# Eight experts in one stream: next expert's tokens gathered in mid-expert, its first products in the last chunk's step

## Chip, cores, metric

One core of a Trainium2 chip runs the kernel. The metric is device time in microseconds, the median of the runs. TensorE multiplies (weights are loaded into it, columns stream through), ScalarE and VectorE work element by element, GpSimd and SyncE mostly issue DMAs here, and 16 DMA engines move data between HBM and SBUF. Engines run side by side and wait for one another by semaphores.

## The reference

Four residual layers over 256 tokens of width 1024: differential attention, a dense SwiGLU, chunked attention, and a SwiGLU with 8 experts of which each token uses two. Then a last RMSNorm. The change touches the experts alone:

```python
def moe_swiglu(h, router, w_gate_up, w_down):
    ...
    logits = (hf @ router).astype(jnp.float32)
    top_vals, top_idx = lax.top_k(logits, TOP_K)
    gates = jax.nn.softmax(top_vals, axis=-1)
    ...
    for e in range(N_EXPERTS):
        y = y + combine[:, e:e + 1] * swiglu(hf, w_gate_up[e], w_down[e])
    return y.reshape(B, S, D)
```

An expert's hidden width is 3584. All is float32.

## The kernel before

**Products.** Float32 is split in two parts that TensorE takes in one pass each: hi (rounded) and lo (the rest). Each product becomes three (`mm3`, L757 to L759): hi by hi, hi by lo, lo by hi.

**Units.** Weights come in units of 1 MiB, [128, 2048]. SyncE loads a unit into one of 6 raw buffers (`load`, L286, issue at L292) as soon as VectorE is done with what the buffer held (`lo_ready`). ScalarE writes its hi part (`hi`, L479, ACTIVATE at L484) into one of 3 buffers as soon as TensorE has used what that held (`units_used`). VectorE subtracts for the lo part (`lo`, L1184, op at L1187). TensorE waits for `lo_ready` ahead of each unit's products (`unit`, L761).

**Experts.** An expert takes only its own tokens, at most 128 slots. Its hidden width is cut in 7 chunks of 512; a chunk has 2 units of gate, 2 of up, 2 of down, each unit 12 of the single products, so 72 per chunk. Chunk c+1's gate and up run while chunk c is split, in this order on TensorE (`chunk`, L1143): gate of c+1; 4 transposes of chunk c's activations (`expert_transpose`, L1063, op at L1067); up of c+1; down of c (`expert_down`, L1070). Beside it ScalarE makes silu of the gate (L655) and the hi part of the transposed activations (aT_hi, L659); VectorE multiplies gate by up (L1503) and makes their lo part (aT_lo, L1507). I call one turn of this a step.

**The border between two experts.** The loop over chunks ends with chunk 5 (`expert`, L1106). Then TensorE transposes chunk 6, gathers the next expert's tokens (`gather_rows`, L1026: it waits for the rows that SyncE loaded from `x_rows` into `one_row`, a part of the tile qk, and transposes them in 8 pieces, L1032), and runs down of chunk 6. The next expert starts with gate and up of its chunk 0, then its first step. The gathered tokens are split by ScalarE (`gather_hi`, L665) and VectorE (`gather_lo`, L1496) into the first half of hT_hi and hT_lo: `hT_hi[:, k, 0:SLOTS]`. The other half, slots 128 to 255, is used only at the kernel's end (`y_hi`, `y_lo`).

**Results.** An expert's result stands in two PSUM banks that the next expert's first down overwrites. ScalarE copies it (`y_copy`, L674, op at L679) after two units of the next expert; TensorE's first down waits for that (`y_ok`). GpSimd stores it (L461). During the last expert GpSimd fetches all results by token (L466, from `y_rows` into qk) and VectorE adds them (`add_rows`, L1544).

Every engine's program is written out by hand, so its order is the order in the code; the loops over experts and chunks are loops on each engine.

Of the kernel before, what the change touches and what calls it, by code (L numbers as in the profile page):

```python
# [36 lines left out]
P = 128  # L37
# [27 lines left out]
NO_SLOT = 1000.0  # L65
ROWS = 2 * SLOTS


# [58 lines left out]
def build_trunk(nc, a, out):  # L127
    with ExitStack() as ctx:
# [156 lines left out]
        def _(sp):  # L285
# [38 lines left out]

            def load_units(e, blk, rows=None):
                load_expert(At(U_MOE, blk), e, 0)
                with sp.Fori(0, N_ECH - 1) as c:
                    load_expert(At(U_MOE + 4, blk + c), e, c + 1)
                    load_expert_down(At(U_MOE + 8, blk + c), e, c)
                if rows is not None:  # L330

                    sp.wait_ge(rows_out, 16 * 2 * TT)
                    sp.wait_ge(ga_mm, rows * 2)
                    sp.dma_start(one_row, bass.AP(x_rows[:].tensor, rows * (ROWS * D), [[D, P], [1, D]])
                                 ).then_inc(rows_ld, 16)
                load_expert_down(At(U_MOE + E_UNITS - 2, blk), e, N_ECH - 1)

            def load_experts():
                with sp.Fori(0, N_EXPERTS - 1) as e:
                    load_units(e, e * N_ECH, e + 1)  # L340
                load_units(N_EXPERTS - 1, (N_EXPERTS - 1) * N_ECH)

            def load_again():
                with sp.Fori(0, N_EXPERTS) as e:
                    load_units(e, e * N_ECH + N_EXPERTS * N_ECH)

# [125 lines left out]
        def _(act):  # L472
# [187 lines left out]

            def gather_hi(g):
                for half in range(2):
                    act.wait_ge(ga_mm, g * 2 + (half + 1))
                    k = slice(4 * half, 4 * half + 4)
                    act.activation(hT_hi[:, k, 0:SLOTS], gathered[:, k], ACT.Copy).then_inc(ga_hi_ok, 1)  # L665

# [15 lines left out]
            def put_copy(n):  # L682

                act.wait_ge(put_mm, n)
                act.activation(put[:], ps[:, 2, 0:SEQ], ACT.Copy).then_inc(put_ok, 1)

            def chunks(blk):
                with act.Fori(0, N_ECH - 1) as c:
                    u = At(U_MOE + 4, blk + c)
                    for j in range(1, 4):  # L690
                        hi(u + j)
                    expert_silu(blk + c + 1, u + 1)
                    expert_aT(blk + c)
                    for j in range(4, 7):
                        hi(u + j)
                hi(At(U_MOE + E_UNITS - 1, blk))
                expert_aT(blk + (N_ECH - 1))

            def expert(e, first=False, last=False):
                blk = e * N_ECH  # L700
                if not first:
                    hi(At(U_MOE, blk))
                    hi(At(U_MOE + 1, blk))
                    y_copy(e, At(U_MOE - 1, blk))
                    hi(At(U_MOE + 2, blk))
                hi(At(U_MOE + 3, blk))
                expert_silu(blk, At(U_MOE + 1, blk))
                hi(At(U_MOE + 4, blk))
                if first:
                    put_copy(1)  # L710
                chunks(blk)
                if not last:
                    gather_hi(e + 1)

            def experts():
                gather_hi(0)
                expert(0, first=True)
                with act.Fori(1, N_EXPERTS - 1) as e:
# [35 lines left out]
        def _(pe):  # L754
# [295 lines left out]

            def gate_or_up(at, bank, g=None):

                for kh in range(2):
                    if g is not None:
                        pe.wait_ge(ga_lo_ok, g * 2 + (kh + 1))
                    h, l = unit(at + kh, 4)
                    for k in range(4):
                        kk = 4 * kh + k
                        mm = mm3(ps[:, bank, :], hT_hi[:, kk, 0:SLOTS], hT_lo[:, kk, 0:SLOTS], h[:, k, :], l[:, k, :],
                                 kk == 0, kk == KT - 1)  # L1060
                    mm.then_inc(units_used, 1)
# [43 lines left out]

            def expert(e, first=False, last=False):  # L1106
                blk = e * N_ECH
                pe.wait_ge(esilu_ok, blk)
                gate_or_up(At(U_MOE, blk), 0, e)
                if first:  # L1110
                    pe.wait_ge(take_ok, 2)
                    put_transpose()
                pe.wait_ge(ea_ok, blk)
                gate_or_up(At(U_MOE + 2, blk), 1)

                if first:
                    pe.wait_ge(put_ok, 1)
                else:
                    pe.wait_ge(y_ok, e)
                chunks(blk)  # L1120
                expert_transpose(blk + (N_ECH - 1))
                if not last:
# [30 lines left out]
            def experts():  # L1153
                gather(1, fresh=True)
                expert(0, first=True)
                with pe.Fori(1, N_EXPERTS - 1) as e:
                    expert(e)
                expert(N_EXPERTS - 1, last=True)
                scatter(1)
# [15 lines left out]
        def _(dve):  # L1175
# [315 lines left out]

            def gather_lo(g):
                for half in range(2):
                    dve.wait_ge(ga_hi_ok, g * 2 + (half + 1))
                    k = slice(4 * half, 4 * half + 4)
                    dve.tensor_tensor(hT_lo[:, k, 0:SLOTS], gathered[:, k], hT_hi[:, k, 0:SLOTS].bitcast(F32),  # L1496
                                      ALU.subtract).then_inc(ga_lo_ok, 1)
# [51 lines left out]

            def chunk(blk, c):  # L1550
                u = At(U_MOE + 4, blk + c)
                for j in range(1, 4):
                    lo(u + j)
                expert_aT(blk + c)
                for j in range(4, 6):
                    lo(u + j)
                expert_a(blk + c + 1, u + 3)
                lo(u + 6)

            def expert(e, first=False, last=False):  # L1560
                blk = e * N_ECH
                if not first:
                    for j in range(3):
                        lo(At(U_MOE + j, blk))
                lo(At(U_MOE + 3, blk))
                if first:
                    places()
                lo(At(U_MOE + 4, blk))
                expert_a(blk, At(U_MOE + 3, blk))
                if last:  # L1570
                    for c in range(N_ECH - 1):
                        chunk(blk, c)
                        if c >= 2:
                            add_rows(*divmod(c - 2, TT))
                else:
                    with dve.Fori(0, N_ECH - 1) as c:
                        chunk(blk, c)
                lo(At(U_MOE + E_UNITS - 1, blk))
                expert_aT(blk + (N_ECH - 1))
                if not last:  # L1580
                    gather_lo(e + 1)

            def experts():
                gather_lo(0)
                take_tokens(0, N_EXPERTS - 1)
                expert(0, first=True)
                with dve.Fori(1, N_EXPERTS - 1) as e:
                    expert(e)
                expert(N_EXPERTS - 1, last=True)
                y_low(1)  # L1590
                add_back(1, N_EXPERTS - 1)
                dve.wait_ge(back_ok, 1)

            def expert_again(e, first):
                blk = e * N_ECH + N_EXPERTS * N_ECH
                for j in range(2):
                    lo(At(U_MOE + j, blk))
                if not first:
                    y_low(e + 1)
                for j in range(2, 4):  # L1600
                    lo(At(U_MOE + j, blk))
                if not first:
                    add_back(e + 1, e - 1)
                dve.wait_ge(put_mm, e + 2)
                take_tokens(1, e + 1)
                lo(At(U_MOE + 4, blk))
                expert_a(blk, At(U_MOE + 3, blk))
                with dve.Fori(0, N_ECH - 1) as c:
                    chunk(blk, c)
# [52 lines left out]
```

## Time and profile before

| | us |
|---|---|
| median of 3 runs | 1472.4 (1472.39 to 1472.48) |
| the profiled execution, its own time | 1471.34 |
| its span, first to last instruction | 1469.4 |
| TensorE busy (products) | 1408.7, 96% |
| VectorE busy | 1111.1, 76% |
| ScalarE busy | 939.8, 64% |
| one expert (626.16 to 746.88) | 120.72 |
| one step within it | 16.81 |

The experts run from about 484 us to the end. In a table of stretches the mean clock is the share of full speed that TensorE was granted. In an order of time each row has its start, its length, the engine, the line of the kernel, what it writes and reads, and in brackets how long the engine stood idle before it and what ended that. PEld is TensorE's loading of weights, which runs ahead of its products; SPq is SyncE's queue.

### The profile page before, as it was taken

The numbers are of one execution on the slowest core, as the hardware profiler recorded it, in microseconds if no ns is written. First come the engines' busy times: TensorE is split into PE (matmuls) and PEld (weight loads), VectorE is DVE, ScalarE is ACT, GpSimd is POOL, SyncE is SP. The second block draws the span as 40 slices with busy tenths as digits, with TensorE's granted clock in tenths as the row PEclk, the third lists the DMA queues.
The fourth block names the chain that finished last, engine by engine and source line by source line (L and its number), as shares of the span: only waits on it lengthen the run. The fifth ranks groups of instructions, "written<-read, shape, count | busy, mean of one in ns | idle before, by whom it ended". The sixth has DMA issues, their size and how long they took to land.

```text
span 1469.4 us, 20430 instructions
## 1 busy us (share of the span) xinstructions
PE 1408.7 (96%) x7366; PEld 1200.8 (82%) x7366; DVE 1111.1 (76%) x923; ACT 939.8 (64%) x863; POOL 60.4 (4%) x73
## 2 busy tenths in 40 slices
PE   7979999999988999999999999999999999999995
PEld 7958999999977788788888888878878888887884
DVE  5557454446457788888888888888888888888996
ACT  4356433434275577777777777777777777777773
POOL 2001100000011300000000000000000000002000
PEclk9999999999999899999999999999999999999998
DMA  9906676754524599999999999999999999999991
GB/s 351 343 28 201 217 241 230 264 177 159 185 65 165 198 396 396 376 365 376 385 364 373 388 357 374 383 370 381 366 372 375 367 390 356 387 386 370 395 396 68
DMA packets 200490, 453.27 MB, mean 308 GB/s; under 512 B 7473, under 2 KB 30194, under 8 KB 200450
## 3 DMA queue, kind: packets, MB, share of 16 engines
q1 hardware_dynamic: 193104, 426.27, 79.6%
q0 software_dynamic: 7136, 26.37, 4.9%
q8 instruction: 26, 0.43, 0.1%
q10 hardware_dynamic: 210, 0.08, 0.0%
q14 instruction: 14, 0.11, 0.0%
HBM read 432.25 MB, written 20.45 MB: 308 GB/s over the span
## 4 chain that ended last, share of the span: by engine, by line
PE 69%; issue 18%; DVE 3%; ACT 2%; POOL 1%; DMA 0%; DVEq 0%; POOLq 0%; ACTq 0%
PE ps L757 22%; PE ps L759 22%; PE ps L758 22%; DVE w_lo L1187 2%; PE ps L1067 1%; ACT w_hi L484 1%; POOL qk L466 1%; PE ps L1047 0%; ACT s L537 0%; PE ps L777 0%; PE ps L968 0%; DMA y_rows<-v 0%; PE ps L906 0%; DVE aT_lo L1507 0%; DVE x L1346 0%
## 5 line engine op out<-in xcount | busy, mean ns | idle before, releaser
L1187 DVE TENSOR_TENSOR w_lo<-raw,w_hi 128x2048 fp32r<-128x2048 f32 x400 | 911.2, 2294 | 212.6 <-ACT w_hi L484 212.1
L484 ACT ACTIVATE w_hi<-raw 128x2048 fp32r<-128x2048 f32 x400 | 766.7, 1919 | 295.4 <-PE ps L759 287.9
L757 PE MATMUL ps<-w_hi,hT_hi 128*128 128x512 f32 (+1 forms) x1376 | 508.2, 369 | 4.6 <-DVE w_lo L1187 3.1
L759 PE MATMUL ps<-w_hi,hT_lo 128*128 128x512 f32 (+1 forms) x1376 | 500.3, 364 | 0.0
L758 PE MATMUL ps<-w_lo,hT_hi 128*128 128x512 f32 (+1 forms) x1376 | 500.2, 364 | 0.0
L757 PEld LDWEIGHTS ps<-w_hi,hT_hi 128*128 128x128 f32 x1376 | 260.9, 190 | 49.3 <-DVE w_lo L1187 8.7
L759 PEld LDWEIGHTS ps<-w_hi,hT_lo 128*128 128x128 f32 x1376 | 260.8, 190 | 41.5
L758 PEld LDWEIGHTS ps<-w_lo,hT_hi 128*128 128x128 f32 x1376 | 261.2, 190 | 38.3
L757 PE MATMUL ps<-w_hi,aT_hi 128*128 128x512 f32 x536 | 209.7, 391 | 10.9 <-DVE aT_lo L1507 9.4
L758 PE MATMUL ps<-w_lo,aT_hi 128*128 128x512 f32 x536 | 208.7, 389 | 0.0
L759 PE MATMUL ps<-w_hi,aT_lo 128*128 128x512 f32 x536 | 208.7, 389 | 0.0
L757 PEld LDWEIGHTS ps<-w_hi,aT_hi 128*128 128x128 f32 x536 | 100.7, 188 | 33.2 <-DVE w_lo L1187 7.3
L759 PEld LDWEIGHTS ps<-w_hi,aT_lo 128*128 128x128 f32 x536 | 100.6, 188 | 21.1
L758 PEld LDWEIGHTS ps<-w_lo,aT_hi 128*128 128x128 f32 x536 | 100.7, 188 | 20.2
L757 PE MATMUL ps<-hT_hi,w_hi 128*128 128x256 f32 x256 | 73.4, 287 | 2.0 <-DVE hT_lo L1255 2.0
L758 PE MATMUL ps<-hT_lo,w_hi 128*128 128x256 f32 x256 | 73.2, 286 | 0.0
L759 PE MATMUL ps<-hT_hi,w_lo 128*128 128x256 f32 x256 | 73.1, 286 | 0.0
L655 ACT ACTIVATE ff<-ps 128x512 f32<-128x512 f32 x56 | 33.5, 599 | 53.1 <-PE ps L759 53.1
L757 PEld LDWEIGHTS ps<-hT_hi,w_hi 128*128 128x128 f32 x256 | 49.8, 195 | 2.1 <-DVE w_lo L1352 2.1
L759 PEld LDWEIGHTS ps<-hT_hi,w_lo 128*128 128x128 f32 x256 | 49.9, 195 | 0.0
L758 PEld LDWEIGHTS ps<-hT_lo,w_hi 128*128 128x128 f32 x256 | 49.8, 195 | 0.0
L1274 DVE CUSTOM_DVE_ANT_0 s<-ps,strip 128x256 f32<-128x256 f32 (+1 forms) x64 | 19.1, 354 | 36.7 <-PE ps L871 26.2
(183 smaller groups left out, 716.5 us busy)
## 6 DMA issues: line engine op xcount, KB each, us to landing
raw<-in_moe_w_gate_up SPq DMA_DIRECT2D x224, 1024.0 KB, 7.5
raw<-in_moe_w_down SPq DMA_DIRECT2D x112, 1024.0 KB, 7.3
raw<-in_dense_w_gate_up SPq DMA_DIRECT2D x22, 1024.0 KB, 5.3
raw<-in_chunk_w_qkv SPq DMA_DIRECT2D x12, 1024.0 KB, 5.0
raw<-in_diff_w_qkv SPq DMA_DIRECT2D x11, 1024.0 KB, 14.8
raw<-in_dense_w_down SPq DMA_DIRECT2D x11, 1024.0 KB, 4.8
y_rows<-qk POOLq DMA_DIRECT2D x9, 512.0 KB, 5.8
raw<-in_diff_w_o SPq DMA_DIRECT2D x4, 1024.0 KB, 12.2
```

The costliest lines, as they stand in the source:

```text
L466: pool.indirect_dma_start(y_back[:, j, t], None, y_rows[:, :], bass.IndirectOffsetOnAxis(row_at[:, j, t:t + 1], 0)).then_inc(y_ld, 16)
L484: act.activation(w_hi[:, at.split, :], raw[:, at.raw, :], ACT.Copy).then_inc(hi_ready, 1)
L655: act.activation(ff[:], ps[:, 0, :], ACT.Silu).then_inc(esilu_ok, 1)
L757: pe.matmul(o, hi_a, hi_b, start=start, stop=False)
L758: pe.matmul(o, hi_a, lo_b, start=False, stop=False)
L759: return pe.matmul(o, lo_a, hi_b, start=False, stop=stop)
L1067: last = pe.transpose(ps[:, 4, f * P:(f + 1) * P], ffa[:, f * P:(f + 1) * P], ident)
L1187: dve.tensor_tensor(w_lo[:, at.split, :], raw[:, at.raw, :], w_hi[:, at.split, :].bitcast(F32), ALU.subtract).then_inc(lo_ready, 1)
L1274: last = dve.tensor_tensor_reduce(s[:, b, m, lo_:lo_ + w], ps[:, 2 * b + m, lo_:lo_ + w], strip[:, head, 256 - w:256], -SCALE, -NEG_INF / ...
```

## The change

The 7 steps of an expert become alike. Its last step now holds gate and up of the next expert's chunk 0 in the place of the next chunk's (`ff_step`), so that units are loaded, split and used in that order: 4 of the next expert's units ahead of the last 2 of this one. For that the next expert's tokens are there earlier: SyncE loads their rows after the loads of step 2, TensorE transposes them between steps 2 and 3 (`GATHER_STEP = 3`), ScalarE and VectorE split them within step 3, into the half of hT_hi and hT_lo that the running expert does not use (`side`, which alternates; hence the loops now take two experts at a turn). `y_copy` moves to the expert's first step, between its second and third unit. The opening of expert 0, the end of expert 7 and the path for experts with over 128 tokens stay as they were.

TensorE's part of the diff:

```diff
-            def expert(e, first=False, last=False):
+            def ff_step(q, side, gathered_of=None, y_free=None, opens=False, ends=False):
+
+                u = At(U_MOE + 4, q)
+                pe.wait_ge(esilu_ok, q + 1)
+                gate_or_up(u, 0, gathered_of, side)
+                expert_transpose(q)
+                pe.wait_ge(ea_ok, q + 1)
+                gate_or_up(u + 2, 1, None, side)
+                if y_free is not None:
+                    pe.wait_ge(y_ok, y_free)
+                expert_down(q, u + 4, opens, ends)
+
+            def expert(e, side, first=False):
                 blk = e * N_ECH
...
-                chunks(blk)
-                expert_transpose(blk + (N_ECH - 1))
-                if not last:
-                    gather_rows(e + 1)
-                expert_down(blk + (N_ECH - 1), At(U_MOE + E_UNITS - 2, blk), False, True)
+                ff_step(blk, side, None, None if first else e, opens=True)
+                with pe.Fori(1, GATHER_STEP) as c:
+                    ff_step(blk + c, side)
+                gather_rows(e + 1)
+                with pe.Fori(GATHER_STEP, N_ECH - 1) as c:
+                    ff_step(blk + c, side)
+                ff_step(blk + (N_ECH - 1), 1 - side, e + 1, ends=True)
...
-                expert(0, first=True)
-                with pe.Fori(1, N_EXPERTS - 1) as e:
-                    expert(e)
-                expert(N_EXPERTS - 1, last=True)
+                gate_or_up(At(U_MOE), 0, 0)
+                pe.wait_ge(take_ok, 2)
+                put_transpose()
+                gate_or_up(At(U_MOE + 2), 1)
+                pe.wait_ge(put_ok, 1)
+                expert(0, 0, first=True)
+                with pe.Fori(0, (N_EXPERTS - 2) // 2) as i:
+                    expert(i * 2 + 1, 1)
+                    expert(i * 2 + 2, 0)
```

ScalarE's and VectorE's steps, and SyncE's loads:

```diff
+            def ff_step(q, y_of=None, gathers=None):
+                u = At(U_MOE + 4, q)
+                hi(u + 1)
+                if y_of is not None:
+                    y_copy(y_of, u + -1)
+                hi(u + 2)
+                if gathers is not None:
+                    gather_hi(*gathers)
+                hi(u + 3)
+                expert_silu(q + 1, u + 1)
+                expert_aT(q)
+                for j in range(4, 7):
+                    hi(u + j)
...
+            def ff_step(q, gathers=None):
+                u = At(U_MOE + 4, q)
                 for j in range(1, 4):
                     lo(u + j)
-                expert_aT(blk + c)
+                expert_aT(q)
+                if gathers is not None:
+                    gather_lo(*gathers)
                 for j in range(4, 6):
                     lo(u + j)
...
+            def load_experts():
+                load_expert(At(U_MOE), 0, 0)
+                with sp.Fori(0, N_EXPERTS - 1) as e:
+                    blk = e * N_ECH
+                    with sp.Fori(0, GATHER_STEP) as c:
+                        load_step(e, c, blk)
+                    load_rows(e + 1)
+                    with sp.Fori(GATHER_STEP, N_ECH - 1) as c:
+                        load_step(e, c, blk)
+                    load_expert(At(U_MOE + 4, blk + (N_ECH - 1)), e + 1, 0)
+                    load_expert_down(At(U_MOE + 8, blk + (N_ECH - 1)), e, N_ECH - 1)
```

TensorE's program at the border, before, from the end of the loop over chunks (ps is PSUM, pT holds a chunk's activations, qk the rows, cst the unit matrix):

```order
L1103 COMPARE_AND_BRANCH
L1064 REGISTER_ALU
L1065 REGISTER_ALU [waits ea_ok]
L1067 MATMUL ps<-cst,pT 128x128 [waits eT_lo_ok]
L1067 MATMUL ps<-cst,pT 128x128 x3
L1029 ISA
L1032 MATMUL ps<-cst,qk 128x128 [waits rows_ld]
L1032 MATMUL ps<-cst,qk 128x128 x7
L763 REGISTER_ALU [waits eT_lo_ok]
L757 MATMUL ps<-w_hi,aT_hi 128x512 [waits lo_ready]
```

The chunk's transposes, the gather's and the down follow each other with no product between. After, the gather stands alone, at the end of the loop over steps 1 and 2:

```order
L1149 COMPARE_AND_BRANCH
L1056 ISA
L1059 MATMUL ps<-cst,qk 128x128 [waits rows_ld]
L1059 MATMUL ps<-cst,qk 128x128 x7
L1152 UNCONDITIONAL_BRANCH
L1152 ISA
L790 ISA [waits esilu_ok]
L784 MATMUL ps<-w_hi,hT_hi 128x512 [waits lo_ready]
```

It moved ahead of step 3's gate, and no transposes of a chunk stand beside it. VectorE's program at the same border before, from the last unit of the expert (w_lo) on:

```order
L1187 TENSOR_TENSOR w_lo<-raw,w_hi 128x2048 [waits hi_ready]
L1506 REGISTER_ALU
L1507 TENSOR_TENSOR aT_lo<-ps,aT_hi 128x512 [waits eT_hi_ok]
L1494 ISA
L1496 TENSOR_TENSOR hT_lo<-ps,hT_hi 128x4x128 [waits ga_hi_ok]
L1494 REGISTER_ALU
L1496 TENSOR_TENSOR hT_lo<-ps,hT_hi 128x4x128 [waits ga_hi_ok]
L1587 REGISTER_ALU
L1587 COMPARE_AND_BRANCH
```

And after, in step 3:

```order
L1549 TENSOR_TENSOR aT_lo<-ps,aT_hi 128x512 [waits eT_hi_ok]
L1536 ISA
L1538 TENSOR_TENSOR hT_lo<-ps,hT_hi 128x4x128 [waits ga_hi_ok]
L1536 REGISTER_ALU
L1538 TENSOR_TENSOR hT_lo<-ps,hT_hi 128x4x128 [waits ga_hi_ok]
L1227 REGISTER_ALU
L1228 TENSOR_TENSOR w_lo<-raw,w_hi 128x2048 [waits hi_ready]
```

The two token copies moved from the expert's end to between a chunk's aT_lo and the w_lo of the same chunk's down.

## Rows read from the trace of the kernel before

**Rows 1.** The page: busy us (share of the span) xinstructions.

```profile
PE 1408.7 (96%) x7366; PEld 1200.8 (82%) x7366; DVE 1111.1 (76%) x923; ACT 939.8 (64%) x863; POOL 60.4 (4%) x73
```

**Rows 2.** Stretches: length; busy PE, PEld, DVE, ACT, POOL; clock; DMA share; GB/s.

```profile
642.97:659.78 16.81, 16.81 (x79) 13.91 (x77) 14.77 (x9) 12.50 (x8) 0.00 (x0) 1.00 1.02 366
626.16:746.88 120.72, 119.31 (x543) 98.11 (x541) 104.53 (x59) 89.28 (x60) 0.56 (x1) 1.00 1.01 372
1347.73:1364.53 16.80, 16.80 (x77) 13.88 (x77) 14.36 (x9) 11.76 (x8) 0.26 (x1) 1.00 1.04 399
```

**Rows 3.** The chain that ended last: start, us, what.

```profile
1072.31 0.44 PE ps L1067 x4
...
1109.00 0.44 PE ps L1067 x4
1125.81 0.44 PE ps L1067 x4
```

**Rows 4.** Order of time at a border; brackets: idle before, and releaser.

```profile
1083.84 0.91 PEld L1032 LDWEIGHTS ps<-cst,qk 128*128 128x128 f32 x8
1085.15 0.68 DVE L1507 TENSOR_TENSOR aT_lo<-ps,aT_hi 128x512 fp32r<-128x512 f32 x1
1085.76 1.28 DVE L1496 TENSOR_TENSOR hT_lo<-ps,hT_hi 128x512 fp32r<-128x512 f32 x2
1085.97 0.49 PE L757 MATMUL ps<-w_hi,aT_hi 128*128 128x512 f32 x1 [0.98 <-DVE aT_lo L1507]
...
1105.98 0.50 PE L757 MATMUL ps<-w_hi,hT_hi 128*128 128x512 f32 x1 [0.42 <-DVE w_lo L1187]
```

**Rows 5.** Order of time in the step before that border.

```profile
1072.15 0.60 PE L1067 MATMUL ps<-cst,pT 128*128 128x128 f32 x4
1072.50 0.48 PE L757 MATMUL ps<-w_hi,hT_hi 128*128 128x512 f32 x1
1073.78 0.68 DVE L1507 TENSOR_TENSOR aT_lo<-ps,aT_hi 128x512 fp32r<-128x512 f32 x1
1075.35 4.49 DVE L1187 TENSOR_TENSOR w_lo<-raw,w_hi 128x2048 fp32r<-128x2048 f32 x2 [0.88 <-ACT w_hi L484]
1077.85 0.19 PEld L757 LDWEIGHTS ps<-w_hi,aT_hi 128*128 128x128 f32 x1
```

**Rows 6.** Order of time after the border, around the copy of the result.

```profile
1091.84 1.09 ACT L679 ACTIVATE v<-ps 128x512 f32<-128x512 f32 x2 [0.88 <-PE ps L759]
1094.76 4.50 DVE L1187 TENSOR_TENSOR w_lo<-raw,w_hi 128x2048 fp32r<-128x2048 f32 x2 [1.48 <-ACT w_hi L484]
1097.11 0.50 PE L757 MATMUL ps<-w_hi,hT_hi 128*128 128x512 f32 x1
```

**Rows 7.** Order of time on SyncE's queue: issues of weight loads.

```profile
527.84 2.50 SPq L292 DMA_DIRECT2D raw<-in_moe_w_down  x2
...
648.54 2.50 SPq L292 DMA_DIRECT2D raw<-in_moe_w_down  x2
```

**Rows 8.** Order of time on GpSimd: the last issue of the scattered rows.

```profile
505.71 1.90 POOL L456 DMA_INDIRECT x_rows<-xn,row_at  x1 [0.30 <-issue]
```

**Rows 9.** DMA issues: what, queue, count, KB each, median us to landing.

```profile
raw<-in_moe_w_gate_up SPq DMA_DIRECT2D x224, 1024.0 KB, 7.5
...
qk<-x_rows SPq DMA_DIRECT2D x7, 512.0 KB, 7.3
...
x_rows<-xn,row_at POOLq DMA_INDIRECT x4, 8.6
```

**Rows 10.** The weight loads of line L292 from 1340 us on.

```profile
DMA to landing us min/median/max: 7.8/10.6/13.3
```

**Rows 11.** Waits of the kernel: us in total, times, longest.

```profile
ACT w_hi L484 <- DMA raw<-in_moe_w_gate_up: 3.9, 4, 1.5
```

**Rows 12.** TensorE's branches: min/median/max ns, first and last start.

```profile
L1156 PEldq COMPARE_BRANCH  x6: 76/208/208, 725.5 to 1329.0; - x6
...
L1170 PEldq COMPARE_BRANCH  x1: 3344/3344/3344, 1457.4 to 1457.4; - x1
```

More of the change, by code:

```diff
@@ L338, in load_experts, with load_step, load_rows @@
[L338 to L341, printed above, removed]
+            def load_step(e, c, blk):
+                load_expert(At(U_MOE + 4, blk + c), e, c + 1)
+                load_expert_down(At(U_MOE + 8, blk + c), e, c)
+            def load_rows(e):
+                sp.wait_ge(rows_out, 16 * 2 * TT)
+                sp.wait_ge(ga_mm, e * 2)
+                sp.dma_start(one_row, bass.AP(x_rows[:].tensor, e * (ROWS * D), [[D, P], [1, D]])).then_inc(rows_ld, 16)
@@ L700, in expert @@
                 blk = e * N_ECH
[L701 to L710, printed above, removed]
-                chunks(blk)
-                if not last:
-                    gather_hi(e + 1)
+                ff_step(blk, None if first else e)
@@ L1104, in chunks, with expert @@
                     chunk(blk, c, False)
[L1106 to L1124 removed]
+            def ff_step(q, side, gathered_of=None, y_free=None, opens=False, ends=False):
[8 more added lines that the diff above has]
+                expert_down(q, u + 4, opens, ends)
+            def expert(e, side, first=False):
+                blk = e * N_ECH
+                ff_step(blk, side, None, None if first else e, opens=True)
[5 more added lines that the diff above has]
+                ff_step(blk + (N_ECH - 1), 1 - side, e + 1, ends=True)
             def expert_again(e, first):
@@ L1548, in add_rows, with expert @@
                                          ALU.mult, ALU.add)
-            def chunk(blk, c):
-                u = At(U_MOE + 4, blk + c)
+            def ff_step(q, gathers=None):
+                u = At(U_MOE + 4, q)
                 for j in range(1, 4):
                     lo(u + j)
-                expert_aT(blk + c)
+                expert_aT(q)
+                if gathers is not None:
+                    gather_lo(*gathers)
                 for j in range(4, 6):
                     lo(u + j)
-                expert_a(blk + c + 1, u + 3)
+                expert_a(q + 1, u + 3)
                 lo(u + 6)
-            def expert(e, first=False, last=False):
+            def expert(e, side):
                 blk = e * N_ECH
[L1562 to L1581, printed above, removed]
+                with dve.Fori(0, GATHER_STEP) as c:
+                    ff_step(blk + c)
+                ff_step(blk + GATHER_STEP, (e + 1, 1 - side))
+                with dve.Fori(GATHER_STEP + 1, N_ECH) as c:
+                    ff_step(blk + c)
             def experts():
@@ L1585, in experts @@
                 take_tokens(0, N_EXPERTS - 1)
[L1586 to L1589, printed above, removed]
+                lo(At(U_MOE + 3))
+                places()
+                lo(At(U_MOE + 4))
+                expert_a(0, At(U_MOE + 3))
+                expert(0, 0)
+                with dve.Fori(0, (N_EXPERTS - 2) // 2) as i:
+                    expert(i * 2 + 1, 1)
+                    expert(i * 2 + 2, 0)
+                blk = (N_EXPERTS - 1) * N_ECH
+                for c in range(N_ECH - 1):
+                    ff_step(blk + c)
+                    if c >= 2:
+                        add_rows(*divmod(c - 2, TT))
+                lo(At(U_MOE + 5, blk + N_ECH - 1))
+                expert_aT(blk + N_ECH - 1)
                 y_low(1)
```

73 lines of the change are left out of this document (45 added, 28 removed).

## The prediction, written before the changed kernel ran

> **What bounds the kernel now.** I read the page first for the busiest engine, then the stretches, the chain of work that ended last, and last the order of time around one border between two experts. On the page TensorE is busy for 1408.7 us of a span of 1469.4 [rows 1]. The table of stretches says why: within an expert's chunks TensorE is busy in every microsecond (16.81 of 16.81), at a granted clock of 1.00, with VectorE busy 14.77 and ScalarE 12.50 [rows 2]. So inside an expert TensorE's own rhythm is the limit: 72 products and 4 transposes every 16.81 us. The chain shows the same rhythm by its transposes: 1109.00 to 1125.81 in mid-expert [rows 3].
>
> At a border the rhythm breaks. From the transposes of chunk 5 of one expert (1072.31) to those of chunk 0 of the next (1109.00) are 36.69 us [rows 3], in which TensorE does two chunks' products. Two chunks in mid-expert take 2 x 16.81 = 33.62. The border so costs 3.07 us. A whole expert agrees: 120.72 - 7 x 16.81 = 3.05 [rows 2]. I take 3.05; there are seven such borders, with the same spacing in the chain each time.
>
> Of these, 0.91 us is work: the eight transposes that turn the next expert's tokens (L1032, [rows 4]). The rest, 3.05 - 0.91 = 2.14, is waiting. Its parts can be seen in the order of time: TensorE stands idle 0.98 before the first product of the last chunk's down, because the transposed activations have only just been split (aT_lo at 1085.15, product at 1085.97), and 0.42 at 1105.98, because VectorE's w_lo is late [rows 4]; the remainder is slower restarts and one more short delay. The cause of the largest part: in mid-expert the up of the next chunk, 1072.50 to 1077.85, lies between a chunk's transposes and its down [rows 5] and hides the splitting; at the border only the eight transposes do.
>
> **The change, part by part.** *First products moved up.* The last step of an expert now holds gate and up of the next expert's chunk 0 where other steps hold those of the next chunk. It is a step like any other, so its 2.14 us of waiting should go; what remains late next is nothing but TensorE itself, at 16.81 us a step.
>
> *The gather moved to mid-expert.* The eight transposes stay: 0.91 us per expert, now ahead of step 3, on the path. TensorE's sequencer waits there for the load of the rows (rows_ld), with all its products behind. The load is issued by SyncE right behind the loads of step 2, whose last two in expert 1 go out from 648.54 [rows 7]. Step 2 itself can only start behind its loads, and step 3 comes 16.81 us after it, so the rows have some 17 us at least to land, and need 7.3 [rows 9]. On SyncE's queue the load stands ahead of step 3's loads and waits for two things: an earlier gather, an expert back, and the scattered rows, whose last issue was at 505.71 with 8.6 to land, about 516, before step 2's loads of expert 0 end at about 530 [rows 7 to 9]. Both cost nothing.
>
> *The token copies on ScalarE and VectorE.* ScalarE's two copies fall where it waits anyway for TensorE's next unit. VectorE's two (hT_lo, 1.28 together [rows 4]) now stand between aT_lo and the w_lo of the down's first unit. In mid-expert that place has some room: aT_lo starts at 1073.78, w_lo at 1075.35 [rows 5]. With the spacing of the border (0.61 from aT_lo to hT_lo, then 1.28 [rows 4]) w_lo could start at 1073.78 + 0.61 + 1.28 = 1075.67, that is 0.32 late or a little less, since one starts before the other's end. The first of its two (4.49 together) ends at about 1077.6 today, and TensorE loads the weights for its products at 1077.85 [rows 5]. So 0.2 of the 0.32 is covered and 0.1 is paid, per expert; its bounds are 0 and 0.32.
>
> *The copy of the last expert's result* (y_copy, 1.09 on ScalarE) keeps its place, between the second and third unit of a step. Today it holds w_lo back to 1094.76, which (4.50 for two) ends at about 1097.0, and TensorE's up starts at 1097.11, some 0.1 late [rows 6]. In the new step four transposes lie between gate and up, 0.35 from the first of them to the next product (1072.15 to 1072.50, [rows 5]), and cover that. I cost it at nothing; without the cover it is 0.1 to 0.2.
>
> *The weights' stream.* A border lets the loads catch up for 3 us, and that goes. An expert moves 42 MiB of weights and 1 MiB of rows, 45.1 MB; in 118.7 us this is 380 GB/s, against 372 now; the trace holds 399 in a stretch of the last expert [rows 2]. Loads land in 7.5 us in the median [rows 9], and ScalarE never waits for them but in the last expert, where four loads of 0.5 MB come on top: landing 10.6, worst 13.3 [rows 10], and ScalarE waits four times, 3.9 in sum [rows 11], while TensorE keeps its step. Without the border's relief just before I allow 0.3 there, between 0 and the longest wait, 1.5.
>
> **The sum.** Per border 3.05 - 0.91 - 0.10 = 2.04; seven make 14.3; less 0.3 is 14.0. The profiled execution took 1471.34 for a span of 1469.4; so 1457.3 for its like. The median is 1472.4, 1.1 more than the profiled one: **1458.4 us**.
>
> **The rivals.**
> *TensorE's code no longer stays.* The loop over experts was one expert long: 236 products with a weight load each and some 34 other instructions, about 506. It is now two experts long: 624 products, about 1340 instructions. Today's branch back, at L1156, takes 0.208; the one branch far forward over code that never ran, at L1170, takes 3.344 [rows 12]. If the longer loop is not kept, each of its two taken branches back costs 3.3 or, with the weights' stream under way, perhaps half as much again: 7 to 10 in all, 1465 to 1468. For it speaks that no loop of this length runs in this trace; against it, that a loop of about 506 costs nothing visible.
> The Trainium skill (Runtime: NRT & Kernel Launch, section Instruction fetch mechanics) says that a branch whose target is outside the loaded window stalls for a fetch, and gives TensorE a store of 2048 instructions, but also speaks of a window of two blocks of 256. By the first the new loop fits and the time is 1458; by the second it does not. Today's loop is of about the size of that smaller window, so its short branches do not decide between the two.
>
> *The shortage moves to mid-expert.* VectorE's two copies cost more than 0.1, or the delay does not die out within the step, since VectorE is busy 14.8 of 16.8 and would have 16.1. At 0.5 to 1.2 per expert instead of 0.1 that is 1461 to 1466.
>
> *Nothing comes of it.* If the stream of weights is the true limit and TensorE's full rows only hide it, the wait goes from the border to the loads, and the time stays within 0.2%, 1469.5 to 1475.3. For it: the DMA engines are busy all the time by the table (1.02). Against: 399 GB/s was reached, 5% more than the 380 that is wanted [rows 2].
>
> *Slower.* The same stream, if what it can hold beside the stores and the row loads is less than 372 GB/s, because the border was what let it recover. The point from which it decides is 45.1 MB in 120.7 us. At 366, the lowest stretch [rows 2], an expert would take 123.2, 2.5 more than now, seven times: about 1490. Against it: over the kernel a load lands in 7.5, well under the 10.6 of the crowded end [rows 9, 10], so the low stretches are not those of a full queue.
>
> **How the numbers follow.** Forecast 0.68, own range 1456.5 to 1461; code 0.12; shortage in mid-expert 0.08; no change 0.07; slower 0.05. All below 1469.5 (0.88) is faster by over 0.2%, which is about what a measurement of this kernel can tell from no change. Taking the forecast and both rivals up to 1467 keeps a little over 8 in 10, so 1456.5 to 1467. The lower end is the forecast with both small terms at zero, 1457.4, and a little spread of the runs.
>
> **What would show it.** In the profile after: the chain's transposes 16.81 apart through the whole stage, but for one interval per expert of 16.81 + 0.9 to 1.1; an expert of 118.6 to 118.8 between borders; the 0.98 before the down's first product gone. Rival one would show a branch of over 3 us at the end of TensorE's loop and a gap of TensorE there, twice. Rival two would show TensorE waiting for w_lo behind hT_lo. The last two would show ScalarE's w_hi waiting for loads, and landings far over 7.5. The prediction is wrong if a border still costs over 2 us or steps in mid-expert grow.

## Result, and the profile after

| | before | after |
|---|---|---|
| median, us | 1472.44 (1472.39 to 1472.51, 4 runs) | 1457.68 (1457.16 to 1458.62, 4 runs) |
| ratio, with its 95% interval | 1 | 0.990 [0.9883, 0.9918] |
| profiled execution | 1471.34 | 1457.75 |
| its span | 1469.4 | 1455.9 |

The change takes 14.8 us off the median, 1.0%; 14.0 were forecast, and the median lies 0.7 under the forecast of 1458.4. That they lie so close is in part luck: some terms were off, in both directions, as shown further down. The page of the kernel after, its busy line (as in [rows 1]) and the two kinds of weight loads (as in [rows 9]):

```profile
PE 1404.0 (96%) x7366; PEld 1200.2 (82%) x7366; DVE 1110.3 (76%) x923; ACT 939.7 (65%) x863; POOL 62.3 (4%) x73
...
raw<-in_moe_w_gate_up SPq DMA_DIRECT2D x224, 1024.0 KB, 8.0
raw<-in_moe_w_down SPq DMA_DIRECT2D x112, 1024.0 KB, 7.4
```

TensorE does the same 7366 products. The loads of gate and up take half a microsecond longer to land (8.0 against 7.5; 7.6 to 8.1 in other profiles of this order, 7.4 and 7.7 in two with the old border kept), which fits a stream that no longer gets 3 us of rest per expert, though it is not shown apart. The stretches after, with the columns of [rows 2]: a step, a whole expert, and the end from the last transposes to TensorE's next job after the last down:

```profile
660.00:676.81 16.81, 16.81 (x82) 14.01 (x81) 14.33 (x8) 12.58 (x11) 0.00 (x0) 1.00 1.04 394
1097.76:1216.27 118.51, 118.51 (x541) 98.14 (x540) 104.42 (x60) 89.28 (x60) 0.53 (x1) 1.00 1.02 380
1430.78:1442.75 11.97, 7.98 (x29) 5.92 (x27) 3.86 (x5) 1.68 (x3) 0.00 (x0) 0.86 0.01 1
```

An expert takes 118.51 where it took 120.72, and TensorE is busy in all of it: no idle time is left there. The last row is one of two places that got worse; the other is in the last expert. Both come back below. The chain of work that ended last (start, us, what), as in [rows 3], through the gather of one expert:

```profile
1131.53 0.44 PE ps L1095 x4
1142.88 0.87 PE ps L1059 x8
1149.22 0.44 PE ps L1095 x4
1166.01 0.44 PE ps L1095 x4
1182.83 0.44 PE ps L1095 x4
1199.62 0.44 PE ps L1095 x4
```

One interval in seven holds the eight transposes and is 17.69 long, 0.88 more than the others, which are 16.79 to 16.82. The transposes at 1199.62 are those of the expert's last chunk, where the border was; nothing marks them any more. The order of time shows why (as in [rows 4, 5]; brackets: idle before, and what ended it):

```profile
1142.72 1.03 PE L1059 MATMUL ps<-cst,qk 128*128 128x128 f32 x8
1143.51 0.48 PE L784 MATMUL ps<-w_hi,hT_hi 128*128 128x512 f32 x1
...
1150.69 0.68 DVE L1549 TENSOR_TENSOR aT_lo<-ps,aT_hi 128x512 fp32r<-128x512 f32 x1
1151.29 1.28 DVE L1538 TENSOR_TENSOR hT_lo<-ps,hT_hi 128x512 fp32r<-128x512 f32 x2
1152.48 4.49 DVE L1228 TENSOR_TENSOR w_lo<-raw,w_hi 128x2048 fp32r<-128x2048 f32 x2
1154.97 0.39 PE L784 MATMUL ps<-w_hi,aT_hi 128*128 128x512 f32 x1
...
1199.46 0.60 PE L1095 MATMUL ps<-cst,pT 128*128 128x128 f32 x4
1201.10 0.68 DVE L1549 TENSOR_TENSOR aT_lo<-ps,aT_hi 128x512 fp32r<-128x512 f32 x1
1205.39 0.39 PE L784 MATMUL ps<-w_hi,aT_hi 128*128 128x512 f32 x1
...
1356.30 1.92 ACT L498 ACTIVATE w_hi<-raw 128x2048 fp32r<-128x2048 f32 x1 [1.55 <-DMA raw<-in_moe_w_down]
...
1360.60 0.50 PE L784 MATMUL ps<-w_hi,aT_hi 128*128 128x512 f32 x1 [0.21 <-DVE w_lo L1228]
...
1433.96 0.50 PE L784 MATMUL ps<-w_hi,aT_hi 128*128 128x512 f32 x1 [2.58 <-DVE aT_lo L1549]
```

At the old border aT_lo starts at 1201.10, ends at 1201.78 and is wanted at 1205.39: the up in between covers it with 3.6 us to spare, where before TensorE stood idle 0.98 for it [rows 4]. In the gather's step VectorE's two copies lie between aT_lo and w_lo and the down's first product has no idle ahead of it. The last two places are in the last expert, where TensorE does wait: 0.21 for a late load, 2.58 ahead of the last down. The branches of TensorE's loop over pairs of experts, as in [rows 12]:

```profile
L1191 PEldq COMPARE_BRANCH  x3: 76/208/208, 851.8 to 1325.9; - x3
...
L1211 PEldq COMPARE_BRANCH  x1: 3901/3901/3901, 1444.2 to 1444.2; - x1
```

**Where the 13.5 of the span went.** Seven experts of 118.53 in the mean (118.51 to 118.55, from transposes to transposes) for 120.68 (120.56 to 120.72) give 7 x 2.15 = 15.05. The last expert, with late loads in one long step of 17.39, takes 0.54 back (96.00 for 95.46 between its first and last transposes). The tail, from the last transposes to the end, takes 25.16 where it took 23.90, another 1.26. The experts begin 0.23 earlier. That gives 13.5.

### The profile page after: what moved, and what is told of

The parts are those of the page before. It is cut to its first block, busy times and chain, and to the rows that moved or that the text cites. A ratio compares the mean times of both kernels' runs of the same rounds, so it can differ in the third digit from the quotient of the medians.

```text
span 1455.9 us, 20415 instructions
## 1 busy us (share of the span) xinstructions
PE 1404.0 (96%) x7366; PEld 1200.2 (82%) x7366; DVE 1110.3 (76%) x923; ACT 939.7 (65%) x863; POOL 62.3 (4%) x73
## 4 chain that ended last, share of the span: by engine, by line
PE 71%; issue 16%; DVE 3%; ACT 1%; POOL 1%; DMA 0%; DVEq 0%; POOLq 0%; ACTq 0%
PE ps L784 23%; PE ps L786 23%; PE ps L785 23%; PE ps L1095 1%; DVE w_lo L1228 1%; POOL qk L480 1%; DMA y_rows<-v 0%; PE ps L1059 0%; PE ps L995 0%; ACT s L551 0%; PE ps L933 0%; ACT w_hi L498 0%; PE ps L804 0%; DVE x L1387 0%; DVE gate L1527 0%
## 6 DMA issues: line engine op xcount, KB each, us to landing
raw<-in_diff_w_o SPq DMA_DIRECT2D x4, 1024.0 KB, 11.9
```

## Experiments

Times are medians beside the median of the kernel before on the same chip, 1472.40 to 1472.58 in all of them. "The change" below is the kernel after, 1457.7.

**1. The gather alone (border_kept).** The kernel before with the gather moved to mid-expert and into the other half of hT; the next expert's first products stay behind the border.

```diff
 (kernel before, TensorE; the other engines alike)
+                    with pe.Fori(1, GATHER_STEP) as c:
+                        chunk(blk, c, False, side)
+                    gather_rows(gathers)
+                    with pe.Fori(GATHER_STEP, N_ECH - 1) as c:
+                        chunk(blk, c, False, side)
...
                 expert_transpose(blk + (N_ECH - 1))
-                if not last:
-                    gather_rows(e + 1)
```

> The kernel before with one half of the change alone: the next expert's tokens are gathered in mid-expert into the other half of the token buffer, but the order at the border stays (last chunk's transposes, its down, then the next expert's gate and up). Theory, that the wait for the last chunk's split is what the border costs and only products in between can hide it: the eight transposes no longer stand in that wait, so 0.9 comes on in mid-expert and TensorE idles longer at the border (the 0.98 becomes about 1.9); VectorE and ScalarE are freed of 1.3 and 1.1 at the border, which may take away the 0.42 and its restart. Net minus 0.7 to plus 0.9 per expert: 1467 to 1479. Rival, that the gather itself was the cost of the border: 1472.4 - 7 x 2.1 = 1458, as with the whole change.

1485.84 (1484.06 to 1488.5), ratio 1.009 [1.0074, 1.0107]: half of the change makes the kernel slower by 13.4, more than the 1467 to 1479 that was expected. The idle time of about 1.9 came as expected; what the clock does behind it had not been reckoned with. The order of time at the second border, and two stretches around it:

```profile
723.21 0.60 PE L1085 MATMUL ps<-cst,pT 128*128 128x128 f32 x4
725.66 0.49 PE L774 MATMUL ps<-w_hi,aT_hi 128*128 128x512 f32 x1 [1.85 <-DVE aT_lo L1532]
...
726.87 0.63 PE L775 MATMUL ps<-w_lo,aT_hi 128*128 128x512 f32 x1
727.29 0.63 PE L776 MATMUL ps<-w_hi,aT_lo 128*128 128x512 f32 x1
```

```profile
708.45:735.33 26.88, 25.03 (x108) 20.36 (x107) 19.96 (x11) 17.19 (x14) 0.56 (x1) 0.94 0.96 360
725.66:730.10 4.44, 4.44 (x13) 3.50 (x14) 2.29 (x1) 0.58 (x1) 0.00 (x0) 0.62 1.04 386
```

From the transposes to the down are 2.45 us, as before (1083.52 to 1085.97 there): the eight transposes that stood here had cost nothing, they filled the wait for the splitting. Taken out, they leave 1.85 idle instead of 0.98, and TensorE's granted clock drops to half (1.2 GHz instead of 2.4) for 3.4 us right behind it: the products come 0.43 apart instead of 0.23. This happens at five of the seven borders, each then 1.5 to 1.6 longer; at the other two the border keeps its 25.3. The sum of the profile: 7 x 0.88 for the gather, 7.8 for the five borders, 1.6 in the tail, which holds another such stretch, make 15.6, and the span is 15.8 longer (1485.2).

**2. The same with the hole filled (border_filled).** Eight transposes of a constant into an unused bank at each border, in the place where the gather's eight had been.

```diff
 (beside border_kept)
                 expert_transpose(blk + (N_ECH - 1))
+                if not last:
+                    for k in range(8):
+                        pe.transpose(ps[:, 7, 0:P], ident, ident)
```

> The gather in mid-expert with the old border kept, as in border_kept, and eight transposes of a constant into an unused bank at each border, in the place where the gather's eight stood before. Theory (the eight transposes at the border ran beside the splitting and cost nothing there; in border_kept TensorE stood idle 1.85 instead of 0.98 in their place, and its granted clock fell at five of seven borders): the border is as long as before, 25.3 + 11.4 from transposes to transposes, the clock stays at 1.00 there, and what is left of the loss is the eight transposes in mid-expert, 7 x 0.88 = 6.2: 1472.4 + 6.2 = 1478.6. Rival (the fall of the clock comes from the moved gather or the loads behind it, not from the idle stretch): 1485.8 as border_kept, with the clock at half behind the border again. Second rival (the eight are on the path at the border too): 1485 with the clock at 1.00 and a border of 26.2.

1478.07 (1477.35 to 1479.38), ratio 1.0042 [1.0026, 1.0059]. Eight useless instructions per border make it 7.8 faster.

```profile
965.94 0.60 PE L1085 MATMUL ps<-cst,pT 128*128 128x128 f32 x4
966.37 1.04 PE L1149 MATMUL ps<-cst 128*128 128x128 f32 x8
968.39 0.49 PE L774 MATMUL ps<-w_hi,aT_hi 128*128 128x512 f32 x1 [0.98 <-DVE aT_lo L1535]
```

The idle time is 0.98 again, all borders are 25.1 to 25.3, and the clock is 1.00 at each. What stays is the gather in mid-expert, 7 x 0.88 = 6.2. So the fall of the clock came from the longer idle stretch and not from the moved gather. And the two halves of the change belong together: the gather's new place costs 6.2, and only products in the border's place earn it back.

**3. The price of the gather (gather_twice).** The eight transposes run twice.

```diff
                 pe.wait_ge(rows_ld, g * 16)
+                for k in range(KT):
+                    pe.transpose(ps[:, 5 + k // 4, (k % 4) * SLOTS:(k % 4 + 1) * SLOTS],
+                                 one_row[:, k * P:(k + 1) * P], ident)
```

> The changed kernel with the eight gather transposes run twice (the same values written twice). Theory, that they stand on TensorE's path with their whole 0.88: 7 x 0.88 = 6.2 more, about 1464. Rival, that they fall into slack and the 17.69 interval is VectorE's two copies: no change, 1457 to 1459.

1463.50 (1461.42 to 1464.35), ratio 0.9936 [0.992, 0.9953], 5.8 over the change. The gather's interval is 18.61 in each expert, that is 16.81 + 1.80, twice the 0.88 and a little. In mid-expert they are wholly on TensorE's path, as predicted; the same eight were free at the border.

**4. Another place (gather_after_step_4).**

```diff
-GATHER_STEP = 3
+GATHER_STEP = 5
```

> The changed kernel with the gather between steps 4 and 5 in place of 2 and 3. Theory, that any mid-expert place has the same room: same time, 1457 to 1459, with one interval of 17.7 per expert, now the sixth. Rival, that the place matters (rows landing late, or VectorE short of time so close to the border's copy): over 1460, with TensorE waiting for the rows or for w_lo.

1457.79 (1457.23 to 1458.66), ratio 0.9901 [0.9885, 0.9918]: the same as the change. The 17.69 is two intervals later, the others stay.

**5. Too early (gather_after_step_0).** The rows are loaded behind step 0's loads and gathered between steps 0 and 1.

```diff
-                    with sp.Fori(0, GATHER_STEP) as c:
-                        load_step(e, c, blk)
+                    load_step(e, 0, blk)
                     load_rows(e + 1)
```

> The changed kernel with the row load behind the loads of step 0 and the gather between steps 0 and 1. Theory, that SyncE's queue is in order and the row load waits for the scattered rows: in expert 0 step 0's loads are out at about 497 and the scattered rows are there at about 516, so the loads of step 1 go out some 17 late; of this 3 to 4 are covered by loads landing early and the rest shows on TensorE in expert 0 alone: 10 to 14 more, 1468 to 1472. The other experts keep 118.5. Rival, that six buffers cover it: 1457 to 1459.

1464.39 (1463.99 to 1465.7), ratio 0.9946 [0.9923, 0.9969]: 6.7 over the change, less than expected, and in the experts all of it in expert 0, whose first interval is 25.33; experts 1 to 6 have the rhythm of the change. The order of time there:

```profile
509.73 0.34 SPq L335 DMA_DIRECT2D qk<-x_rows  x1
510.50 2.97 SPq L293 DMA_DIRECT2D raw<-in_moe_w_gate_up  x4
...
518.16 1.91 ACT L497 ACTIVATE w_hi<-raw 128x2048 fp32r<-128x2048 f32 x1 [8.00 <-DMA raw<-in_moe_w_gate_up]
...
522.45 0.79 PE L781 MATMUL ps<-w_hi,hT_hi 128*128 128x512 f32 x1 [5.27 <-DVE w_lo L1223]
```

The load of the rows waits on SyncE for the scattered rows, until 509.73, and the weight loads stand in line behind it: they leave at 510.50 where in the change the first of them left at 499.46. ScalarE then lacks them for 8.00, and TensorE stands idle for 5.27. Of the 7.64 by which 25.33 exceeds the gather's 17.69, this idle time is the larger part; the rest is mostly the clock again, which is granted at 0.71 in the mean from 522.45 to 530.20, with products 0.43 apart at first. This is the wait that the prediction looked for in the queue and found harmless at step 3. Step 3 is early enough; two steps earlier the same line of code costs 7.

**6. A longer loop (loop_2300).** TensorE's inner loops over steps are written out, so that the loop over two experts has some 2300 instructions instead of 1340.

```diff
-                with pe.Fori(1, GATHER_STEP) as c:
+                for c in range(1, GATHER_STEP):
                     ff_step(blk + c, side)
                 gather_rows(e + 1)
-                with pe.Fori(GATHER_STEP, N_ECH - 1) as c:
+                for c in range(GATHER_STEP, N_ECH - 1):
```

> The changed kernel with TensorE's inner loops over steps written out, so that the loop over two experts has about 2300 instructions where it had about 1340. Theory of the code rival, that a loop is kept up to some length between: each of the two taken branches back takes 3.3 or more where it took 0.208, 1457.7 + 7 to 8 = 1465. If code of this length is still kept, or is fetched ahead across a branch: no change, 1457 to 1459, branches at 0.208.

1462.63 (1461.17 to 1465.67), ratio 0.9941 [0.9924, 0.9958], 5.0 over the change. The branches, the queue that brings TensorE's code, and TensorE behind the two branches that are taken:

```profile
L1191 PEldq COMPARE_BRANCH  x3: 76/4777/5587, 853.0 to 1331.4; - x3
```

```profile
q8 instruction: 57, 0.93, 0.3%
```

```profile
858.06 0.49 PE L784 MATMUL ps<-w_hi,hT_hi 128*128 128x512 f32 x1 [1.47 <-issue]
...
1097.66 0.49 PE L784 MATMUL ps<-w_hi,hT_hi 128*128 128x512 f32 x1 [2.25 <-DVE w_lo L1228]
```

Here the rival on the code can be seen: a branch back takes 4.8 and 5.6 us, of which the queued products hide all but some 2 (the two steps are 18.57 and 19.33), and 57 packets of code are fetched where the change fetches 30 and the kernel before 26. (The second wait ends with a late w_lo, so the profile does not put all of its 2.25 to the branch.) In the change none of this is there: its branch takes 0.208. The Trainium skill (Runtime: NRT & Kernel Launch, section Instruction fetch mechanics) gives TensorE a store of 2048 instructions; that loops of 506 and 1340 are kept and one of 2300 is not agrees with it. The same section's window of two blocks of 256 does not agree with 0.208 for a loop of 1340.

**7. How much the stream holds (stream_plus_quarter, stream_plus_half).** Each step of experts 0 to 6 loads another 0.25 or 0.5 MB that nothing reads (MORE is 512 or 1024 columns).

```diff
+            def more(n):
+
+                sp.wait_ge(more_ld, n * 16 + 16)
+                sp.dma_start(spare[:, 0:MORE], bass.AP(a["moe_w_down"].tensor, 0, [[D, P], [1, MORE]])
+                             ).then_inc(more_ld, 16)
+
+            def load_step(e, c, blk, extra=True):
+
+                if extra:
+                    more(blk + c)
```

> The changed kernel with 0.25 MB more loaded per step of experts 0 to 6 into a tile that nothing reads: 1.84 MB more per expert, 46.9 MB in 118.54 us, 396 GB/s. Theory, that TensorE is the limit and the stream holds about 399: the same time within 3 us, 1457 to 1461, with landings well over 8 us. Rival, that the stream is the limit at 380: 1.84 MB / 380 GB/s = 4.8 per expert, 34 more, 1491.

> The changed kernel with 0.5 MB more loaded per step of experts 0 to 6 into a tile that nothing reads: 48.8 MB per expert, which in 118.54 us would be 411 GB/s. Theory, that the stream holds about 399: now it is the limit, 48.8 / 0.399 = 122.2 per expert, 3.7 more, seven times: about 1483, ScalarE waiting for loads and TensorE's steps longer than 16.81. If the stream holds more than 411: no change.

1462.74 (1462.46 to 1463.69), ratio 0.9934 [0.9918, 0.9951], and 1491.98 (1491.94 and 1492.02), ratio 1.0128 [1.0098, 1.0157]. Stretches over several experts, of the quarter and of the half:

```profile
557.40:1100.19 542.79, 542.56 (x2465) 447.96 (x2464) 478.13 (x267) 407.46 (x274) 2.74 (x5) 1.00 1.04 394
```

```profile
557.50:1119.16 561.66, 551.36 (x2465) 445.19 (x2464) 481.31 (x266) 407.33 (x275) 2.74 (x5) 1.00 1.04 396
```

At 394 GB/s TensorE still has nearly all its time; at 396 it no longer has: ScalarE waits 136.6 us for loads of gate and up in this stretch, and an expert takes 123.4 (557.5 to 680.9, seven steps). So the stream's limit with this mix of loads is 396, against 380 that the change needs: about 4% is left. The rival "slower", a stream that can't hold 372, is out, and so is "nothing comes of it". The half took longer than the 1483 expected, for two reasons. The stream is full a little earlier than at the 399 of [rows 2], so that the seven experts take 30 more (122.9 for 118.5 in the mean) instead of 26. And one step of the last expert takes 21.26, some 4 more, where the results' four loads come on top. The quarter, too, lies above its 1457 to 1461. Its 5.1 come from the same two places: 2.3 over the seven experts (0.05 to 0.50 each), and a step of 20.01 in the last expert, 2.6 longer than the 17.39 of the change.

**8. The change again (changed_again).** No edit, to see how far its tail repeats.

> The changed kernel once more, beside the runs below on the same chip. 1457 to 1459. If the half-clock stretch of 3.4 us in the last down is chance, this profile may lack it, and the span is then about 1454.6; if it follows from the idle time ahead of it, it is there again.

1457.35 (1456.25 to 1458.17), ratio 0.9897 [0.988, 0.9913]. Order of time, and the stretch of the last down:

```profile
1362.16 0.50 PE L784 MATMUL ps<-w_hi,aT_hi 128*128 128x512 f32 x1 [0.65 <-DVE w_lo L1228]
...
1435.59 0.50 PE L784 MATMUL ps<-w_hi,aT_hi 128*128 128x512 f32 x1 [2.58 <-DVE aT_lo L1549]
```

```profile
1435.60:1442.73 7.13, 5.72 (x24) 4.41 (x24) 0.74 (x2) 1.09 (x2) 0.00 (x0) 1.00 0.00 0
```

The same wait of 2.58, and this time no fall of the clock behind it; the tail is 23.51, 1.65 shorter. But the late loads cost 1.03 here (a step of 17.84), and the experts begin 1.1 later. Two profiles of one kernel with the same span of 1455.9 so lose it in different places. Over all runs, eleven profiles have this wait unfilled, 2.57 to 2.60 long. In seven of them the clock falls to half at its end or right behind it: six of the eight with the change's order at the border, and one of the three with the old order.

**9. The wait before the last down filled (tail_filled).** Twenty unused transposes there, in the change.

```diff
                 expert_transpose(blk + N_ECH - 1)
+                for k in range(20):
+                    pe.transpose(ps[:, 7, 0:P], ident, ident)
                 expert_down(blk + N_ECH - 1, At(U_MOE + 4, blk + N_ECH - 1), False, True)
```

> The changed kernel with 20 transposes of a constant, not used, in TensorE's wait of 2.58 us between the last chunk's transposes and its down. If the half clock in that down follows from the idle time, it does not come, and the time is up to 1.3 below the changed kernel's (1456.4), with less spread between runs. If it is chance, time and spread stay (1457 to 1459).

1456.15 (1455.25 to 1456.52), ratio 0.9888 [0.9872, 0.9905], 1.2 under changed_again beside it. Its profile has the clock at 1.00 through the last down; since that of changed_again has too, the two profiles don't decide, and the medians, whose runs overlap (1456.25 to 1456.52), only lean to it. The size fits: 1.65 in six of eight profiles (experiment 8) is 1.2 in the mean.

**10. The results fetched in paces (results_paced).** GpSimd issues the four fetches of the results about half a step apart instead of in one go, and VectorE adds the last two of them behind the last aT_lo.

```diff
                 for t in range(TT):
+                    if j + t > 0:
+                        pool.wait_ge(units_used, At(U_MOE + (N_EXPERTS - 1) * E_UNITS + 10 + 3 * (2 * j + t)).count())
                     pool.indirect_dma_start(y_back[:, j, t], None
...
-                    if c >= 2:
-                        add_rows(*divmod(c - 2, TT))
+                    if 3 <= c <= 4:
+                        add_rows(*divmod(c - 3, TT))
...
                 expert_aT(blk + N_ECH - 1)
+                for i in range(2, 4):
+                    add_rows(*divmod(i, TT))
```

> The changed kernel with two edits in the last expert: GpSimd fetches the results in four parts half a step apart, and the last two of VectorE's four additions of results stand behind its last split instead of ahead of its last w_lo. Theory: the one step of 17.39 goes back to 16.81 (0.58), and TensorE's last wait of 2.58 shrinks by some 0.75, because w_lo no longer starts behind an addition: 1.3 less, about 1456.4. Rival, that the 17.39 has another cause than the crowd of loads: only the 0.75, about 1457.

1454.77 (1454.63 to 1455.48), ratio 0.9882 [0.9865, 0.9898]; under the 1456.4 expected; the slowest of its runs is under the fastest of the change. Order of time:

```profile
1357.90 2.18 POOL L482 DMA_INDIRECT qk<-y_rows,row_at  x1 [19.64 <-PE ps L788]
...
1432.61 0.50 PE L786 MATMUL ps<-w_hi,aT_hi 128*128 128x512 f32 x1 [1.84 <-DVE aT_lo L1551]
```

The long step of the last expert is gone (16.81 throughout), and the last wait is 1.84 instead of 2.58, because VectorE no longer has an add of 1.28 ahead of its last w_lo. That is 1.03 and 0.71 less than in the profile of changed_again; its span is 2.9 longer, and the other 1.2 of that lie ahead of the experts, which the edit does not touch. Between the medians are 2.6. So the edit accounts for 1.7, and part of the 2.6 is where the experts happened to begin. This has the lowest median of all versions: 17.6 under the kernel before.

**11. Both (results_paced_tail_filled).** Fourteen unused transposes in the 1.84.

> results_paced with fourteen unused transposes in the last wait of TensorE (1.84) before the last down. Theory (the wait ends with VectorE's aT_lo whatever TensorE does meanwhile, and the clock was at 1.00 there in results_paced's profile): 1454.8 as results_paced, within 0.5. Rival (part of results_paced's executions hold a half-clock stretch in the last down that its profile does not show): 1453.5 to 1454.3. Rival (the fourteen delay the down): over 1455.5.

1455.53 (1454.76 to 1456.29), ratio 0.9884 [0.9868, 0.9901]. No gain; the runs overlap with those of results_paced. By its median it meets the rival that the fourteen delay the down, but their tails are alike (22.78 with the filling, 22.80 without), and the experts began 1.6 later in this profile. Where the clock stays up, the filling has nothing to give.

## Why the prediction was right, and where its terms were off

**The border.** Predicted: waiting of 2.14 per border goes, transposes of 0.91 stay. Measured: an expert is 2.15 shorter instead of 2.04. The transposes cost 0.88, and steps in the border's place are 16.8 as all others. The mechanism was right. One reading of it was not: I called 0.91 of the border's 3.05 work and the rest waiting, as if they followed each other. Runs 1 and 2 show that the eight transposes lay inside the wait for the splitting: without them the border is as long, or longer. The subtraction still gave the right sum, because the change takes away the whole border and pays for the transposes elsewhere.

**VectorE's copies**, 0.10 per expert within 0 to 0.32: w_lo in the gather's step starts 1.79 behind aT_lo (1150.69 to 1152.48) against 1.57 before [rows 5], so 0.22 later instead of 0.32, and the interval they fall in is 16.80 to 16.83, so TensorE pays 0.03 at most. The term was too large by 0.6 to 0.7 over the seven experts.

**The last expert's loads**, 0.3 within 0 to 1.5: 0.58 and 1.03 in the two profiles of the change, 0.1 in that of loop_2300 and nothing in that of gather_after_step_4. Right in kind; its size changes from execution to execution. In both profiles with the loads spread (experiments 10 and 11) it is gone; since one profile without that lacks it too, it is likely but not shown that the spreading always removes it.

**The tail** was not in the sum at all. The wait of 2.58 was there before (it ended at 1448.73, with the clock at 1.00 behind it); in the profile after it is followed by 3.41 us at half clock, from 1435.27, which costs 1.65 by the tail of changed_again. The rest of the tail is 0.4 shorter than before, so 1.3 is lost; why it is shorter is open. The fall of the clock need not come with the change: changed_again has the same wait without it, and border_kept has the fall with the old order. Whether the change makes it more frequent (six profiles of eight against one of three) is not decided. I had looked at the border's idle times for their length alone, and not asked what the clock does behind one.

**The step from profile to median.** I added 1.1, by which the median before lies above its profiled execution. After, it does not: the profiled execution took 1457.75, 0.45 more than the 1457.3 forecast for it, and the median is 1457.68. That the median lies under the forecast is due to this allowance and not to the kernel. The near hit is luck to this extent, and to the extent that the experts' gain, 0.7 larger than forecast, stands against the tail's 1.3.

**What was costed at nothing** was nothing: y_copy, the row load on SyncE's queue, the wait for the rows. The scattered rows were there sooner than I reckoned (by 509.7 in the run of experiment 5, not 516), on the harmless side; experiment 5 shows what the same wait costs two steps earlier.

**The rivals.** Code: at 1340 instructions the loop is kept (0.208), at 2300 it is not. Shortage in mid-expert: TensorE's loading of weights waits for w_lo 1.0 us in all from 520 to 1430. Nothing comes of it, and slower: the stream can hold 396, 16 more than is wanted (experiment 7).

## What to carry to other kernels

Work that stands in a wait is free there and costs its full length elsewhere: before moving it, ask what fills the hole, and move something longer into it. An idle stretch of TensorE had two prices here, its own length and what the clock lost behind it, so a longer one cost more than it added; a few unused transposes told the two apart in one run. When a loop is doubled to alternate buffers, look at its branch back in the trace, and count the room that the transfer stream has left, by loading something useless until it gives.

## What the runs showed of the hardware

- An idle stretch of TensorE of about 0.98 left the granted clock at 1.00 at all fourteen borders of two kernels (before, border_filled); 1.85 was followed by 3.4 us at half clock at five borders of seven (border_kept); 2.6 ahead of the last down was followed by it in seven profiles of eleven, and in one of two of the same kernel. Why one border loses the clock and the next does not is open.
- Loops of about 506 and 1340 TensorE instructions were branched back in 0.208 us; one of about 2300 took 4.8 and 5.6, of which some 2 showed in the products each time.
- The weights' stream held 394 to 396 GB/s for over 500 us with TensorE at full clock beside it; the landing time of the loads of gate and up rose from 8.0 (at 380) to 11.9 (394) and 12.7 (396).
